# Ending program blocks without GpSimd's drain in a five-stage encoder with a mixture of experts

**Profiler page.** How to read it: one execution, slowest core, us unless ns; L and a number is a source line. 1 busy time by engine, 2 the same in 40 slices (tenths; PEclk the granted TensorE clock), 3 DMA queues, 4 the chain that set the end, 5 groups by cost and what they waited for, 6 DMA issues and landing times.

```text
span 1341.2 us, 21877 instructions
## 1 busy us (share of the span) xinstructions
PE 1203.2 (90%) x5939; PEld 1010.3 (75%) x5939; DVE 888.6 (66%) x1111; ACT 852.0 (64%) x1017; POOL 281.4 (21%) x264
## 2 busy tenths in 40 slices
PE   4999999965999999991599999999999999999972
PEld 3998888954778888881378888888888778888851
DVE  5574555343567676653488886565788788888874
ACT  6438888353566665641477775555677677777772
POOL 1000000013022232111013322212232433323320
PEclk9999999955999999995699999999999999999996
DMA  5251110075222224201999988787899999999985
GB/s 188 94 212 40 39 39 16 0 271 156 79 88 83 82 85 132 79 33 35 367 353 388 385 336 296 269 308 265 327 389 380 356 374 377 385 382 380 401 308 234
DMA packets 68710, 302.06 MB, mean 225 GB/s; under 512 B 11883, under 2 KB 22636, under 8 KB 44098
## 3 DMA queue, kind: packets, MB, share of 16 engines
q1 hardware_dynamic: 50850, 262.96, 50.5%
q0 software_dynamic: 17824, 38.66, 11.6%
HBM read 264.57 MB, written 44.43 MB: 230 GB/s over the span
## 4 chain that ended last, share of the span: by engine, by line
PE 35%; DMA 11%; issue 2%; POOL 1%; DVE 1%; POOLq 1%; ACT 1%; ACTq 0%; DVEq 0%; SPq 0%
PE ps_g L1905 11%; PE ps_ey L1942 11%; PE ps_u L1905 10%; DMA h_dram<-y_sb,ix_y 6%; PE ps_ex L1896 2%; DMA ex<-u_dram,ix_x 1%; POOL ix_x L1818 1%; PE ps_eh L1928 1%; DMA late_dram<-y_sb,ix_a 1%; POOLq L1752 1%; DMA z_late<-late_dram,ix_b 1%; DMA out<-cz 0%; DMA raw_d<-in_w_down 0%; DVE g_lo L2067 0%; DVE d_lo L2067 0%
## 5 line engine op out<-in xcount | busy, mean ns | idle before, releaser
L2067 DVE TENSOR_TENSOR d_lo<-raw_d,d_hi 128x2048 fp32r<-128x2048 f32 x62 | 139.5, 2292 | 53.2 <-ACT d_hi L1974 50.8
L2067 DVE TENSOR_TENSOR g_lo<-raw_g,g_hi 128x2048 fp32r<-128x2048 f32 x64 | 143.9, 2289 | 46.3 <-ACT g_hi L1974 46.3
L2067 DVE TENSOR_TENSOR u_lo<-raw_u,u_hi 128x2048 fp32r<-128x2048 f32 x64 | 143.8, 2289 | 10.9 <-ACT u_hi L1974 10.7
L1974 ACT ACTIVATE g_hi<-raw_g 128x2048 fp32r<-128x2048 f32 x64 | 119.2, 1909 | 34.2 <-DMA raw_g<-in_w_gate 25.2
L590 PE MATMUL pj<-h_hi,w_hi 128*128 128x432 f32 x336 | 123.2, 367 | 0.1
L590 PE MATMUL pj<-h_lo,w_hi 128*128 128x432 f32 x336 | 120.5, 359 | 0.0
L590 PE MATMUL pj<-h_hi,w_lo 128*128 128x432 f32 x336 | 120.2, 358 | 0.0
L1974 ACT ACTIVATE u_hi<-raw_u 128x2048 fp32r<-128x2048 f32 x64 | 118.7, 1906 | 0.0
L1905 PE MATMUL ps_g<-g_hi,ex_hi 128*128 128x512 f32 x280 | 112.5, 402 | 5.2 <-DVE ex_lo L2083 5.2
L1974 ACT ACTIVATE d_hi<-raw_d 128x2048 fp32r<-128x2048 f32 x62 | 115.0, 1907 | 0.0
L1905 PE MATMUL ps_u<-u_hi,ex_hi 128*128 128x512 f32 x280 | 113.5, 405 | 0.0
(11 more groups left out here) (292 smaller groups left out, 2696.7 us busy)
## 6 DMA issues: line engine op xcount, KB each, us to landing
raw_g<-in_w_gate SPq DMA_DIRECT2D x64, 1024.0 KB
raw_u<-in_w_up SPq DMA_DIRECT2D x64, 1024.0 KB, 9.8
raw_d<-in_w_down SPq DMA_DIRECT2D x64, 1024.0 KB, 10.7
k_win<-k_dram POOLq DMA_DIRECT2D x20, 384.0 KB, 5.5
w_raw<-in_w_in SPq DMA_DIRECT2D x14, 512.0 KB, 3.9
late_dram<-a_g SPq DMA_DIRECT2D x11, 512.0 KB, 6.5
xh<-in_x SPq DMA_DIRECT2D x10, 512.0 KB, 6.2
h_dram<-xh SPq DMA_DIRECT2D x10, 512.0 KB, 2.7
```

Source lines behind the costliest of these rows:

```text
L1974: act.activation(hi[c][:, :], raw[c][:, :], ACT.Copy).then_inc(hi_done, 1)
L2067: dve.tensor_tensor(lo[c][:, :], raw[c][:, :], hi[c][:, :].bitcast(F32), ALU.subtract).then_inc(lo_done, 1)
```

**Timings so far.**

- median of 3 runs: 1351.04 us (1347.7 to 1357.88)
- profiled execution, its own time: 1343.24 us
- its span in the profile: 1341.2 us
- TensorE busy: 1203.2 us (90%)
- VectorE, ScalarE busy: 888.6 us (66%), 852.0 us (64%)
- GpSimd busy: 281.4 us (21%)
- granted TensorE clock, mean: 0.946

**Task.**

```python
def expert_dispatch(u, eid, gates, w_g, w_u, w_d):
    ...
    def run_block(args):
        tok, e = args
        xb = u_pad[tok]
        hid = jax.nn.silu(xb @ w_g[e]) * (xb @ w_u[e])
        return hid @ w_d[e]
    ...
    return jnp.zeros((n + 1, d), yb.dtype).at[row_tok].add(yb)[:n]

def encode(x, meta_tokens, layers, ln_final_g):
    ...
    h = jnp.concatenate([meta, x], axis=1)
    cos, sin = rope_tables(h.shape[1])
    for l in range(DEPTH):
        p = {name: arr[l] for name, arr in layers.items()}
        h = h + mixer(rmsnorm(h, p['ln_mix_g']), cos, sin, p)
        h = h + hier_moe(rmsnorm(h, p['ln_ffn_g']), p)
    return rmsnorm(h, ln_final_g)[:, N_META:]
```

**Modification.** Each of the six program blocks is opened with the option that leaves out the drain of GpSimd when the block ends. The meeting of the engines at the end of the block stays, and so do all instructions inside the blocks.

```diff
@@ in semaphores @@
-        with nc.Block() as block:
+        with nc.Block(no_gpsimd_drain=True) as block:
             @block.sync
             def _(sp):
                 for one in made:
@@ in project @@
-        block = ctx.enter_context(nc.Block())
+        block = ctx.enter_context(nc.Block(no_gpsimd_drain=True))
```

**Outcome.** Change in run time: -0.45%.

| | before | after |
|---|---|---|
| median of 22 runs each | 1349.02 us | 1343.42 us |
| lowest and highest | 1340.65, 1357.88 us | 1334.52, 1351.8 us |
| ratio of the times | | 0.9955 (95%: 0.9934 to 0.9975) |
| profiled execution, its span | 1343.24, 1341.2 us | 1338.42, 1336.4 us |
| instructions | 21877 | 21895 |

A forecast was written before the change was run, and what follows sets the result against it. TensorE was taken to bound the loops (90% busy), with the change acting only in block ends. Gains of 2 us at the program's end, 0.5 in mix and 0.5 in the clears made 3 us: 1348 us, range 1340 to 1356.

The forecast's parts named there:

- The bound: At the six block ends: gain no more than the gaps, near 12 us without their landings, under 1%.
- a drain begun on arrival is over where GpSimd comes early: In project, keys and plan: GpSimd idle 264.98, 18.79 and 7.83 us before the gaps ended, so no drain exposed.
- the size at the program's end: End of experts: 3.19 us to land, 5.4 us left for drain and closing, 2 us taken as gain.
- mix: At mix's end: of 3.91 us after GpSimd's last issue, at most some 0.7 us is drain; 0.5 us taken.
- the block of clears: Semaphore clears between project and keys: 0.5 us taken as gain.
- The rival: In experts: the loop starts at another phase, waits longer on GpSimd's transfers, ends near 1358 us; slower by over 1% 0.05.

**Why the prediction was right in its direction and range, and where its terms were wrong.**

**The main cause.** At the program's end GpSimd's drain stood alone: it began at 1334.9 us, after the last transfer had been waited for and the other engines were done, and lasted 6.11 us. Without it, the tail, which is the time from the end of GpSimd's last issue of a transfer to the end of the span, fell from 8.68 to 2.54 us. With the drain left out in the last block alone the kernel took 1338.58 us against 1348.12, a ratio of the runs of 0.9963 (0.9932 to 0.9995), with the same short tail. The second part is mix (the block of attention and router), where the drain ran for 5.68 us and its last 2.3 us lay behind the arrival of SyncE, the last of the other engines; there the gap from GpSimd's last issue to its first instruction in the next block, plan, fell from 3.91 to 1.71 us. With the drain left out in mix alone the ratio was 0.9989 (0.9961 to 1.0016). The two ratios multiply to 0.9952, against 0.9955 with all six drains left out.

**What held.** The forecast was 1348 us with 1340 to 1356 as the range, and faster by about 3 us; it became 1343.42 us, 5.6 us below the 1349.02 of before. The range was wide enough to take in no gain at all, so that the time fell into it says little of the terms. The bound held: the gain can be no more than the gaps between blocks. So did the claim that a drain begun on arrival is over where GpSimd comes early: in project, keys and plan the drains (6.14, 3.06 and 0.27 us) were done 261, 18.5 and 7.5 us before the last engine began its own.

**What failed: the size at the program's end.** The forecast gave 3.19 us of the tail to the last transfer's landing, left 5.4 us for the drain and the closing of the program, and took 2 us of these as the drain. It was 6.11 us. None of the rows that the forecast used bears on this split: the timeline leaves drains out, while the view of the block's line shows this one with its 6110 ns. The 5.4 us were also too few. The 3.19 us, taken from the transfer before, hold 0.93 us in which GpSimd prepared its next issue (the chain of waits shows the landing at 1330.65 and the next issue at 1331.58); the last landing was waited for until 1334.83, 2.26 us after its issue.

**What failed: mix.** The forecast said that at most 0.7 us of the 3.91 us behind GpSimd's last issue were the drain, and took 0.5; it was 2.20. It set the landing of mix's last transfer, which writes the list of tokens by expert, at 3.19 us, from a transfer of 4 KB rows at the program's end. The list's entries have 8 bytes, and SyncE, which waits for them, went on at 624.8, about 1.2 us after the issue had ended at 623.59. The rest was the drain.

**What failed: the block of clears.** Half a microsecond was forecast for the small block in which SyncE clears semaphores. GpSimd's drain took 0.041 us and was over 2.6 us before SyncE ended the clears. This end became longer by some 0.07 us, as the engines that still drain now tell of it by a separate instruction.

**The sum.** 6.1 and 2.2 us, less some 0.3 us for those instructions at the four other ends, make 8.0 us, where the forecast's terms made 3. The runs gave 6.1 us (3.4 to 8.9), so the sum lies within the interval. The two profiled spans differ by 4.9 us, as the inside of the blocks was longer after, most of all in mix (323.86 us before, 325.65 after). That is not assigned to a cause: over six traces mix took from 323.86 to 331.94 us and the experts from 692.94 to 697.14 us, with no change inside them but one early drain. Only the longest mix goes with something in the trace, a mean granted TensorE clock of 0.91 against 0.92 to 0.94.

**The rival.** The forecast feared a slower time if the experts' loop started at another phase against its transfers. No such change of the block's length appeared (697.03 us before, 697.14 after). That a shifted loop brought the gain is not borne out either: with the drain left out in mix alone, which starts the loop from a shorter gap, the ratio of 0.9989 (0.9961 to 1.0016) leaves out the 0.9955 of the whole change.

**What a drain waits for.** At the program's end it worked off something that GpSimd's own transfers had left behind, though all had landed; what that is, no row shows. A second drain right behind the first took 0.040 us and not 6.11. With an extra drain placed in an idle stretch of GpSimd some 27 us before the end, the last one took 0.212 us, and the tail was 2.78 us, nearly as short as with no drain at all. So some 6 us of the tail could be had with all drains kept, by the trace of that one run.

The Trainium skill, page "Perfetto Trace Analysis", section "Sequencer-only Instruction (DRAIN, etc)", says that the profiled duration of such an instruction is its execution, without the wait for semaphores ahead of it. The trace agrees: GpSimd waited for its last transfer from 1332.57 on, the semaphore instruction behind that wait shows 0.02 us at 1334.83, and the drain's 6.11 us begin only at 1334.91.

**What to carry to other kernels.**

In this kernel a block's end cost what its last engine still had to do. So read the view of the block's own line, where each engine's drain stands with start and duration, before gaps are divided by guess. GpSimd's drain was free where GpSimd came early and bare where it came last, after many transfers of its own. There it was left out, as every transfer is waited for by a semaphore, or run earlier under a wait. A landing time is taken from a transfer of the same size and without the next issue's preparation.

**What the runs showed of the hardware.**

GpSimd's drain grew with the transfers that GpSimd had issued since the last one, though their landings had been waited for: 6.110 us after 74 transfers, 3.872 after 44 (20 indirect, 24 plain; mix's drain left out, so drained in plan), 0.212 after 2, and 0.040 after none. That is 0.083, 0.088 and 0.106 us for each, an estimate from three points with different mixtures of transfers. In mix, with all drains kept, the drain lasted 3.67 us beyond the end of GpSimd's last issue, 0.083 us for each of the 44, with the last landings inside it. The drain does not go with the bytes: GpSimd's queue moved 30.71 MB by the 74 transfers and 7.95 MB by the 44. Its packets (10656 and 7168) grow nearly as the transfers do, so the runs do not tell which of these two counts. A drain that was left out in mix passed its backlog to the next one, in plan.

A drain also waits for GpSimd's ordinary work: that of keys ran from 277.95 to 281.00, over the product that ended at 280.94. The extra drain ahead of GpSimd's last long wait does not fit the count: it lasted 11.38 us after 72 transfers, for which 0.083 us each would give 6.0. It covered the issue and landing of a transfer (issued from 1308.2, landed 8.2 us later) and went on for some 3.0 us behind it; why that much stays open.
